# Turning y for the GLU with transposing DMAs of SyncE's queue instead of TensorE

### Which function is being tuned?

```python
x = x + rmsnorm(out, g_post)            # out = y @ w_out
proj = rmsnorm(x, g_pre) @ w_in         # (B, 2048, 2048)
val, gate = proj[..., :1024], proj[..., 1024:]
u_pool, u_ssm, q = val[..., :384], val[..., 384:768], val[..., 768:]
y_pool = pool_mixer(u_pool, ...)        # causal means over 2, 4, 8, 16 steps, minus u, mapped
# s5_mixer(u_ssm): 24 groups of 16 channels, 64 complex states each
hs = associative_scan(h[t] = lam_bar * h[t-1] + b_bar @ u[t])
y = gelu(real(c @ hs) + d_skip * u)     # (B, L, 384)
z = y @ w_glu                           # (B, L, 768)
y_ssm = z[..., :384] * sigmoid(z[..., 384:])
y_att = memory_attention(q, mem, ...)   # 4 heads, 256 memory tokens
y = concatenate([y_pool, y_ssm, y_att], -1) * silu(gate)
```

### What was edited?

The transposes on TensorE and the copies on ScalarE go. `turn_y` has SyncE's queue do the same with one transposing DMA for each third, from `Hs` to `Ug`, and waits for that third's GELU. In a tile's gate stage, the first two turns stand behind the stores of row blocks 4 and 5 of the tile before; the stores of 6 and 7 come behind the turn of the next tile's third row block, and the last turn of y stands behind that tile's fifth row block. The matmuls of the GLU wait for the three DMAs, the rotation back that overwrites `Hs` waits for the DMA that reads it, and the first scores of the next tile wait for the GELU of the first third.

```diff
--- before.py
+++ after.py
@@ -286,8 +286,7 @@
         u_t = [sig(f"u_turned{c}", tn[1:], 16) for c in range(3)]
         utr = sig("u_transposed", [(0, c) for c in range(3)])
         ug_cp = sig("ug_copied", [(0, c) for c in range(3)])
-        ytr = sig("y_transposed", [(n, c) for n in tn for c in range(3)])
-        yg_cp = sig("yg_copied", [(n, c) for n in tn for c in range(3)])
+        y_t = [sig(f"y_turned{c}", tn, 16) for c in range(3)]
         qmm = sig("q_matmul", [(n, a) for n in tn for a in range(2)])
         q_cp = sig("q_copied", [(n, a) for n in tn for a in range(2)])
         pmm = sig("pool_matmul", [(n, k) for n in tn for k in range(3)])
@@ -403,6 +402,11 @@
                 e.dma_start_transpose(out=Ug[c].v([[128, 8], [1, 128]]),
                                       in_=Um[n].v([[128, 8], [1, 128]], off=1024 * c)).then_inc(u_t[c].sem, 16)
 
+            def turn_y(n, c):
+                e.wait_ge(gelu.sem, gelu.at(n, c))
+                e.dma_start_transpose(out=Ug[c].v([[128, 8], [1, 128]]),
+                                      in_=Hs[c % 2].v([[128, 8], [1, 128]])).then_inc(y_t[c].sem, 16)
+
             def load_next(front):
                 if fpos[front] + 3 < len(fronts):
                     load_front(fronts[fpos[front] + 3])
@@ -446,8 +450,11 @@
                 turn_x(front)
                 load_next(front)
 
+            turn_y(0, 0)
+            turn_y(0, 1)
             for f in of_tile(1)[:3]:
                 advance(f)
+            turn_y(0, 2)
             for f in of_tile(1)[3:7]:
                 advance(f)
             for n in range(1, N):
@@ -469,13 +476,16 @@
                     load_next(f)
                 store(n - 1, 4)
                 store(n - 1, 5)
+                turn_y(n, 0)
+                turn_y(n, 1)
                 for f in F[2:3]:
                     turn_x(f)
                 store(n - 1, 6)
-                for f in F[3:4]:
+                store(n - 1, 7)
+                for f in F[3:5]:
                     advance(f)
-                store(n - 1, 7)
-                for f in F[4:7]:
+                turn_y(n, 2)
+                for f in F[5:7]:
                     advance(f)
             e.wait_ge(gmm.sem, gmm.at(N - 1, 7))
             for j in range(8):
@@ -577,10 +587,6 @@
                 e.wait_ge(ymm.sem, ymm.at(n, c))
                 e.activation(out=Hs[c % 2].v([[16, 8], [128, 8], [1, 16]]),
                              in_=(pX if c else pS).v([[128, 8], [16, 8], [1, 16]]), func=AF.Gelu_apprx_tanh).then_inc(gelu.sem, 1)
-
-            def yg_copy(n, c):
-                e.wait_ge(ytr.sem, ytr.at(n, c))
-                e.activation(out=Ug[c].v(), in_=tr[(c + 1) % 2].v(), func=AF.Copy).then_inc(yg_cp.sem, 1)
 
             def decay_rows(n, c):
                 if c > 0:
@@ -639,13 +645,8 @@
                         if n > 0 and F:
                             square(F[4])
                         lag_copy(n, 1)
-                    if k == 2:
-                        yg_copy(n, 0)
-                        yg_copy(n, 1)
                     if k == 5:
                         y_gelu(n, 2)
-                    if k == 6:
-                        yg_copy(n, 2)
                     if F:
                         for at, i in here:
                             if at == k:
@@ -930,9 +931,9 @@
                 if part == 0:
                     e.wait_ge(scan.sem, scan.at(n, c, 1))
                     if c == 2:
-                        e.wait_ge(ytr.sem, ytr.at(n, 0))
+                        e.wait_ge(y_t[0].sem, y_t[0].at(n))
                     elif n > 0:
-                        e.wait_ge(ytr.sem, ytr.at(n - 1, 2 - c))
+                        e.wait_ge(y_t[2 - c].sem, y_t[2 - c].at(n - 1))
                     cs = csT.v([[-1548, 2], [1, 516]], off=1548 + 516 * c)
                     a, b, a1, b1, op = hi, lo, hi1, lo1, ALU.subtract
                 else:
@@ -1400,7 +1401,8 @@
             def glu(n, u):
                 h, c = divmod(u, 3)
                 if u == 0:
-                    e.wait_ge(yg_cp.sem, yg_cp.at(n, 2))
+                    for k in range(3):
+                        e.wait_ge(y_t[k].sem, y_t[k].at(n))
                 elif u == 1:
                     e.wait_ge(gate.sem, gate.at(n, 7))
                 else:
@@ -1446,15 +1448,6 @@
                     ins = e.transpose(tr[c % 2].v([[1, 128]], off=k * 128),
                                       Um[0].v([[1, 128]], off=(8 * c + k) * 128), identb.v())
                 ins.then_inc(utr.sem, 1)
-
-            def y_transpose(n, c):
-                e.wait_ge(gelu.sem, gelu.at(n, c))
-                if c == 2:
-                    e.wait_ge(yg_cp.sem, yg_cp.at(n, 0))
-                for j in range(8):
-                    ins = e.transpose(tr[(c + 1) % 2].v([[1, 128]], off=j * 128), Hs[c % 2].v([[1, 128]], off=j * 128),
-                                      identb.v())
-                ins.then_inc(ytr.sem, 1)
 
             def state_in(n, c):
                 if n == 0:
@@ -1513,7 +1506,7 @@
                     if n == 0:
                         e.wait_ge(t_cp.sem, t_cp.at(2))
                     else:
-                        e.wait_ge(yg_cp.sem, yg_cp.at(n - 1, 2))
+                        e.wait_ge(gelu.sem, gelu.at(n - 1, 0))
                     e.wait_ge(q_cp.sem, q_cp.at(n, 1))
                     if tiles[n][1] == 0:
                         e.wait_ge(kT_cp.sem, kT_cp.at(tiles[n][0]))
@@ -1770,8 +1763,6 @@
                 y_out(n, 1)
                 if n > 0:
                     gate_chunk(n, 1)
-                y_transpose(n, 0)
-                y_transpose(n, 1)
                 state_in(n, 2)
                 gate_chunk(n, 2)
                 gate_chunk(n, 3)
@@ -1779,7 +1770,6 @@
                 gate_chunk(n, 5)
                 y_out(n, 2)
                 gate_chunk(n, 6)
-                y_transpose(n, 2)
                 gate_chunk(n, 7)
 
             gate_phase(0)
```

### Where does the old version spend its time?

One profiled execution on the slowest core, in us unless ns is written; L12 is line 12 of the kernel. 1 busy time (PEld: TensorE's weight loads), 2 busy tenths in 40 slices (PEclk: granted clock), 3 DMA queues, 4 the chain that ended last, 5 costly groups with the idle time before them and its releaser, 6 DMA issues.

```text
span 968.0 us, 16624 instructions; the slowest of 8 cores (958.8 to 968.0 us)
## 1 busy us (share of the span) xinstructions
PE 901.8 (93%) x5474; PEld 446.8 (46%) x5520; DVE 674.6 (70%) x791; ACT 625.8 (65%) x911; POOL 179.1 (18%) x227
## 2 busy tenths in 40 slices
PE   1788869999999999998999999999999999999976
PEld 0576334444555445443555444544555455444433
DVE  4873549667876668666777668666976768666748
ACT  6676478467864797367664797368855796278624
POOL 1400601312030111212040111212030212111020
PEclk9987889999999999998999999999999999999988
DMA  8916705739755796359744796349754894159144
GB/s 249 268 42 174 113 1 134 161 65 233 206 108 112 160 251 153 66 97 209 186 118 105 160 240 170 68 98 231 184 115 115 177 230 106 34 109 217 32 166 175
DMA packets 124596, 141.24 MB, mean 146 GB/s; under 512 B 91808, under 2 KB 96608, under 8 KB 124512
## 3 DMA queue, kind: packets, MB, share of 16 engines
q1 hardware_dynamic: 113568, 107.01, 41.6%
q0 software_dynamic: 10800, 33.10, 19.8%
q10 hardware_dynamic: 144, 0.07, 0.0%
HBM read 88.57 MB, written 33.55 MB: 126 GB/s over the span
## 4 chain that ended last, share of the span: by engine, by line
PE 87%; ACT 4%; DMA 3%; issue 3%; DVE 2%; SPq 0%; POOL 0%; ACTq 0%; DVEq 0%; POOLq 0%
PE ps_all L1417 37%; PE ps_all L1603 21%; PE ps_all L1395 8%; PE ps_all L1410 6%; PE ps_all L1546 3%; PE ps_all L1524 2%; DMA out<-slot_a 1%; DMA xn<-x 1%; PE ps_all L1504 1%; PE ps_all L1479 1%; PE ps_all L1497 1%; PE ps_all L1455 1%; PE ps_all L1662 1%; PE ps_all L1705 1%; ACT PY L546 1%
## 5 line engine op out<-in xcount | busy, mean ns | idle before, releaser
L1603 PE MATMUL ps_all<-late,Gt 128*128 128x512 bf16 x994 | 229.0, 381 | 10.0 <-DVE Gt L991 6.8
L1417 PE MATMUL ps_all<-slot_a,wi 128*128 128x512 bf16 x832 | 190.2, 385 | 1.6 <-ACT wi L688 1.3
L1417 PE MATMUL ps_all<-late,wi 128*128 128x512 bf16 x832 | 187.2, 383 | 3.1 <-DVE slot_a L967 3.1
L1603 PEld LDWEIGHTS ps_all<-late,Gt 128*128 128x128 bf16 x1024 | 95.9, 98 | 132.4 <-issue 25.8
L1417 PEld LDWEIGHTS ps_all<-late,wi 128*128 128x128 bf16 x832 | 80.2, 99 | 99.4 <-issue 7.1
L1417 PEld LDWEIGHTS ps_all<-slot_a,wi 128*128 128x128 bf16 x832 | 79.9, 99 | 97.7 <-issue 8.4
L1287 POOL TENSOR_TENSOR st_in<-st_in,small 128x1 f32<-128x1 f32 x72 | 51.1, 710 | 283.2 <-ACT junk L510 283.2
L564 ACT ACTIVATE junk<-ps_all 128x1024 bf16<-128x1024 f32 x64 | 65.5, 1023 | 56.5 <-PE ps_all L1603 54.7
L967 DVE SCALAR_TENSOR_TENSOR late<-ps_all,st_out,gpost 128x1024 f32<-128x1024 f32 x40 | 51.2, 1281 | 40.4 <-ACT st_out L573 34.4
L1294 POOL TENSOR_TENSOR Gt<-late,Gt 128x512 bf16<-128x512 f32 x48 | 55.4, 1156 | 127.7 <-DVE late L876 126.4
L510 ACT ACTIVATE junk<-xn 128x1025 bf16<-128x1025 f32 x67 | 70.8, 1056 | 11.4 <-DMA xn<-x 10.8
(11 more groups left out here) (150 smaller groups left out, 1284.8 us busy)
## 6 DMA issues: line engine op xcount, KB each, us to landing
xn<-x SPq DMA_DIRECT2D x59, 512.0 KB, 4.5
out<-late SPq DMA_DIRECT2D x40, 512.0 KB, 5.6
late<-x POOLq DMA_DIRECT2D x32, 512.0 KB, 8.4
slot_a<-x POOLq DMA_DIRECT2D x24, 512.0 KB, 7.8
out<-slot_a SPq DMA_DIRECT2D x24, 512.0 KB, 5.8
Gt<-w_in SPq DMA_DIRECT2D x9, 512.0 KB, 16.3
xn<-mem SPq DMA_DIRECT2D x8, 512.0 KB, 4.2
wi<-x SPq DMA_DIRECT2D x8, 512.0 KB, 8.9
```

What stands on the lines that cost most here:

```text
L1417: ins = e.matmul(bank.v([[1, 512]], off=512 * h), lhsT=wi.v([[1, 128]], off=dc * 2048 + col), rhs=hTs[n % 2].v([[1024, 4], [1, 128]], off= ...
L1603: ins = e.matmul(out_bank(n, j).v([[1, 512]], off=512 * h), lhsT=Gt.v([[1, 128]], off=c * 1024 + j * 128), rhs=wo.v([[1, 512]], off=c * 10 ...
```

### How long did it take before?

| | us |
|---|---|
| median of 3 runs | 973.53 |
| lowest and highest | 973.38 to 976.64 |
| the profiled execution's own time | 969.58 |
| its span, from the first to the last instruction (slowest of 8 cores) | 968.0 |
| TensorE busy | 901.8 (93%) |
| VectorE busy | 674.6 (70%) |
| ScalarE busy | 625.8 (65%) |

### Did it help?

Slower: a run takes 0.81% more time than it did.

| | before | after |
|---|---|---|
| median, us (16 runs each) | 973.43 | 982.92 |
| ratio to before, 95% interval | | 1.0081 (1.0058 to 1.0104) |
| profiled execution's own time, us | 969.58 | 979.14 |
| spans of the 8 cores, us | 958.8 to 968.0, mean 964.2 | 966.3 to 977.6, mean 971.3 |
| TensorE busy, us | 901.8 | 895.3 |

The change makes the kernel 0.8% slower. The ratio is the figure to use: it leaves out the runs that count as slow (one die at a lower clock, or over 1.5% above the fastest run of the same kernel), and the medians do not.

The account below looks back on a forecast made before the run. TensorE, busy for 93% of the span, was taken to bound the kernel. Saving 1.6 us a tile less 0.3 and 0.4 gives 0.9, or 7 us in eight tiles: 973.5 - 7 = 966.5 us, range 960 to 975.

Parts of the forecast that it names:

- the places of the other turns in SyncE's order: SyncE's queue, turns other than the third: harmless, as their GELUs end before the next row block is ready; no cost counted.
- The landing time that was used: Transposing DMA of SyncE's queue, issue to landing: 3.3 us in the median, 3.0 the least, 9.2 the most.
- The net saving: Whole tile: 1.6 - 0.3 - 0.4 = 0.9 us saved, 7 us in eight tiles.
- 1.6 us a tile: TensorE, gate stage: saved by dropping three transpose groups, taken from 1.5 to 1.8 us; 12.8 us in all.
- 0.3 for VectorE: Last y_out of a tile: VectorE, nearly full, delivers the rotated state late and takes back 0.3 us a tile.
- 0.4 for the landing of the third turn: Ahead of the GLU's first weights: 4.1 us left for the landing, behind a load of x; 0.4 us a tile lost.
- the stretch that held the first two groups: Fifth tile's gate stage, TensorE: two transpose groups hold the weight loads from 574.43 to 575.63 us, 1.20 us.
- the one that held the third: Gate stage, TensorE: the third transpose group costs an estimated half of the first two, 0.6 us, less some overlap.
- a slack of 0.94 us: Last y_out: rotated state finished at 588.87 us, TensorE there at 589.81, and it will come 1.2 us earlier.
- the strongest way to slower: Third turn takes 9.2 us in every tile: TensorE waits 5.1 us each, about 1002 us; chance of slower 0.14.

### Why was the prediction wrong?

**The main cause.** The first two turns of y in each tile are issued just when GpSimd's accumulating residual loads of the last row blocks are in flight: the load of row block 7 is issued 0.1 us behind the first turn. The profile counts the packets of both queues on the same 16 DMA engines. A turn's packets take 1.5 us when nothing of GpSimd's queue runs beside them, and 6.9 us in the median for the first third, up to 11.2. With two stores of its own queue ahead of it on top, the first turn landed 14.1 us after its issue in the median and 19.3 at most. VectorE's third rotation of the tile overwrites the buffer `Hs` that this turn reads, and was ready to after 14.2 us, so it waited, up to 5.2 us at a time, and TensorE waited for VectorE, 9.3 us in all on the slowest core. Cutting two of the residual loads short, with everything else in place, took the kernel from 0.8% slower than before the change to 0.9% faster (964.4 us), and the same cut in the kernel before was worth only 0.16%, 1.6 us. So the meeting of turns and loads cost about 15 us of the kernel's time: 16.7 less 1.6. Moving the two turns behind the stores of row blocks 6 and 7, when those loads have landed, brought it to 968.6 us.

**The step that failed** is the sentence that the places of the other turns in SyncE's order look harmless, because their GELUs end before the next row block is ready. That looked only at whether the queue would be kept waiting. It did not ask what was in flight at the moment of the issue, nor what a late landing would hold: the third rotation on VectorE. The forecast of 966.5 us, with a range of 960 to 975, so had no term for the first two turns at all. In the mean core of the profiled execution, TensorE's waits for the rotated state alone were 3.7 us, and the slower clock around long waits comes on top: its lower level was granted for 5.1 us in the mean core, where it had 1.3 before. An estimate from these is that the mean core lost up to 1.9 us by it, half of the 3.8 us between them.

**The landing time that was used** was 3.3 us, the median of the turns of x. Those are issued at quieter times. The same trace of before had the warning: 14 of its turns ran beside more than 100 packets of GpSimd's queue, and took 3.8 us for their packets where those beside none took 1.5. The Trainium skill, DMA: Bandwidth & Descriptors, section Queues, rings and completion order, says that each DMA engine takes turns between the queues that have work, packet by packet. The trace is in line with that, but no run here tests it: turns have packets of 256 bytes and GpSimd's loads mean packets of 3 KB (33.10 MB in 10,800), and the first turns slowed down from 1.5 to 6.9 us, the load of row block 7 from 8.0 to 11.1. That doesn't explain the slow spell whole, in which the engines moved 53 to 56 GB/s in all. The addition has a part in it: with the two loads overwriting instead of adding, no first turn took over 14 us to its last packet where 8 of 48 had, and the kernel took 966.2 us. Why an adding load and a turn slow each other so much is not shown.

**The net saving came out as counted, in part by luck.** Counted were 1.6 us a tile, less 0.3 for VectorE and 0.4 for the landing of the third turn: 0.9 us. In a tile without a late turn the gate stage, up to the GLU, takes 31.87 us in place of 32.76, and that is 0.89. With the residual loads cut short in both kernels, the turns by DMA were worth about 7.3 us, where 7 were forecast. The terms were another matter. Without the transposes, the stretch that held the first two groups is 0.89 us shorter (not 1.2), the one that held the third 0.45 (not 0.6). What took 0.45 back was not VectorE: gate chunk 2 now reached its start before ScalarE had done the SiLU of gate chunk 0, and waited 0.40 us for it. The prediction gave VectorE a slack of 0.94 us, up to 589.81 us, but the matmuls that start there read `Tg` and `Ug` and not the rotated state. Those that need it start later:

```profile
588.79 0.16 DVE L946 TENSOR_TENSOR Hc<-late 128x4 f32<-128x4 f32 x1
...
590.56 0.62 PE L1504 MATMUL ps_all<-W,late 64*128 64x128 bf16 x16
```

The state is complete at 588.95 us, so the slack was 1.6 us, and TensorE still finds the state ready when it comes 0.89 us earlier. The third turn's landing cost TensorE nothing in tiles 2 to 8 when this turn alone went by DMA. The first tile gained nothing: its gate stage took 36.6 us in the mean core after the change, 35.0 before, with 1.9 us of waiting for the third turn in it.

**The third turn** was feared more than it deserved. It stood in the strongest way to slower, with 9.2 us in every tile and 1002 us. With only this turn done by DMA it landed after 3.1 us in the median, 6.6 at most, and the kernel took 970.1 us, 0.5% less than before. In the changed kernel it made TensorE wait 3.5 us in the mean core. On the slowest core its one wait, of 2.8 us, is in the first tile, where every variant with this turn by DMA has one. The waits in later tiles of other cores (1.7 us in the mean core) are a follow-on: the turns ahead had pushed the whole queue back, and with the turns clear of the loads they nearly vanish (0.2 us with the short loads).

**Which way it ended was open for one more reason.** The time is that of the slowest of 8 cores. Before, 49 of the 56 gate stages (tiles 2 to 8 on 8 cores) took the same 32.8 us; after, 27 of the 56 took longer than that. Such delays add up differently on each core, and the slowest lost 9.6 us where the mean core lost 7.1.

### What carries over to other kernels?

When work moves to a DMA, look up in the trace what else is in flight at the moment of its issue, on every queue, and not only whether its own queue is free: here the kernel took 982.9 us with two turns issued beside GpSimd's adding loads, and 968.6 us with the same turns issued some 9 us behind the last of them. Take the landing time from transfers that meet the same traffic, and compare the worst of them with the slack of the first engine that waits, which may be one that must overwrite the source. Putting the new transfer ahead of older work to speed it up can cost more than it gives: with the stores moved behind the turns the kernel took 988.0 us.

### What did the runs show of the hardware?

- A transposing DMA of 128 x 1024 bf16 within SBUF needs 1.5 us for its packets when GpSimd's queue is idle, 3.8 us in the kernel before when over 100 packets of those loads ran beside it, and 6.9 us (up to 11.2) for the first turns, beside its accumulating loads and right behind two stores. The load of row block 7 suffers as well: 11.1 us in place of 8.0 from issue to last packet, 18.6 at most.
- Issuing is slow too when the queue is clogged: a transposing DMA took SyncE 1.23 us to issue in the quiet, and in the changed kernel up to 8.35 us for a turn of y and 10.85 for a turn of x, and everything behind it waited. In the kernel before, none took over 2.8 us.
- With the accumulation left out of the loads of row blocks 6 and 7, at the same bytes, the last packet of a first turn came 12.5 us after the issue at most in place of 15.1, the landing 14.4 in place of 19.3, and the kernel took 966.2 us in place of 982.9.
- TensorE's granted clock fell to the lower of its two levels (1.2 GHz) during waits of 3.50 and 3.85 us on the slowest core, for 3.4 and 6.8 us. After the longer wait, 16 matmuls took 1.03 us in place of 0.62.
